# Six seams between matmul stages: third slab, row sums, and low parts issued at other places

**Profiler page.** The page is one execution under the profiler, slowest core; times in us unless marked ns, Lnnn a source line. Parts: engine busy times, 40 slices in busy tenths (PEclk is TensorE's granted clock), DMA queues, the critical chain, the costliest instruction groups (busy, mean ns, idle before and its releaser), DMA issues.

```text
span 1989.5 us, 27336 instructions
## 1 busy us (share of the span) xinstructions
PE 1933.3 (97%) x11328; PEld 1532.2 (77%) x11328; DVE 1169.2 (59%) x1961; ACT 772.8 (39%) x1135; POOL 0.2 (0%) x4
## 2 busy tenths in 40 slices
PE   8999999999999989999999999999999999999998
PEld 5677778788888866587888888777777678888887
DVE  4347567656564488767565654467677565343344
ACT  5765545413232321454232323444455544232231
POOL 0000000000000000000000000000000000000000
PEclk9999989999999989999999999999999999999999
DMA  6112211454554234414554533211111123232311
GB/s 255 59 48 85 107 34 62 170 208 175 202 189 156 88 98 135 133 65 151 198 197 184 211 148 106 88 64 66 64 65 65 43 86 109 102 106 85 106 64 43
DMA packets 42420, 229.94 MB, mean 116 GB/s; under 512 B 6388, under 2 KB 9492, under 8 KB 16824
## 3 DMA queue, kind: packets, MB, share of 16 engines
q1 hardware_dynamic: 41336, 226.59, 32.3%
q10 hardware_dynamic: 960, 1.60, 0.2%
HBM read 217.38 MB, written 2.11 MB: 110 GB/s over the span
## 4 chain that ended last, share of the span: by engine, by line
PE 89%; DVE 5%; ACT 4%; issue 2%; DMA 0%; DVEq 0%; ACTq 0%
PE ps L664 22%; PE ps L666 21%; PE ps L665 21%; PE ps L1255 2%; PE ps L1434 1%; PE ps L1068 1%; PE ps L1090 1%; PE ps L1399 1%; DVE wl L2167 1%; PE ps L727 1%; ACT wh L141 1%; PE ps L729 1%; PE ps L728 1%; PE ps L1421 1%; PE ps L1074 1%
## 5 line engine op out<-in xcount | busy, mean ns | idle before, releaser
L664 PE MATMUL ps<-hh,wh 128*128 128x512 f32 x1232 | 504.6, 410 | 19.4 <-DVE cu L2676 8.1
L666 PE MATMUL ps<-hh,wl 128*128 128x512 f32 x1232 | 483.4, 392 | 0.0
L665 PE MATMUL ps<-hl,wh 128*128 128x512 f32 x1232 | 482.5, 392 | 0.0
L2167 DVE TENSOR_TENSOR wl<-raw,wh 128x2048 fp32r<-128x2048 f32 (+2 forms) x187 | 340.1, 1825 | 148.1 <-ACT wh L141 148.1
L141 ACT ACTIVATE wh<-raw 128x2048 fp32r<-128x2048 f32 (+1 forms) x168 | 282.8, 1689 | 335.4 <-PE ps L666 229.9
L664 PEld LDWEIGHTS ps<-hh,wh 128*128 128x128 f32 x1232 | 233.4, 189 | 79.8 <-issue 17.4
L666 PEld LDWEIGHTS ps<-hh,wl 128*128 128x128 f32 x1232 | 232.6, 189 | 50.0
L665 PEld LDWEIGHTS ps<-hl,wh 128*128 128x128 f32 x1232 | 233.5, 190 | 46.8 <-issue 3.4
L2293 DVE SCALAR_TENSOR_TENSOR xT<-ps,mod,xT 128x512 f32<-128x512 f32 (+1 forms) x88 | 61.2, 700 | 144.1 <-PE ps L666 135.6
L664 PE MATMUL ps<-ffnHh,wh 128*128 128x512 f32 x240 | 93.4, 389 | 0.0
L665 PE MATMUL ps<-ffnHl,wh 128*128 128x512 f32 x240 | 93.4, 389 | 0.0
(11 more groups left out here) (484 smaller groups left out, 2911.2 us busy)
## 6 DMA issues: line engine op xcount, KB each, us to landing
raw<-in_m SPq DMA_DIRECT2D x64, 1024.0 KB, 4.9
raw<-in_ada SPq DMA_DIRECT2D x48, 1024.0 KB, 4.9
raw<-in_ffn SPq DMA_DIRECT2D x32, 1024.0 KB, 6.9
raw<-in_hin SPq DMA_DIRECT2D x20, 1024.0 KB, 4.9
raw<-in_win SPq DMA_DIRECT2D x10, 1024.0 KB, 7.1
raw<-in_cin SPq DMA_DIRECT2D x8, 1024.0 KB, 5.1
cus<-cu SPq DMA_DIRECT2D x112, 66.0 KB, 2.0
raw<-in_cw SPq DMA_DIRECT2D x4, 1024.0 KB, 5.1
```

Of the source, the lines that this page charges most:

```text
L664: pe.e.matmul(out, wh[:, k, c], xh(k), start=i == 0, stop=False)
L665: pe.e.matmul(out, wh[:, k, c], xl(k), start=False, stop=False)
L666: t = pe.e.matmul(out, wl[:, k, c], xh(k), start=False, stop=i == n - 1)
L2167: t = dve.e.tensor_tensor(P.WL[p % NSPLIT][:, k, :], P.raw[n % NRAW][:, k, :], P.WH[p % NSPLIT][:, k, :].bitcast(F32), ALU.subtract)
```

**Timings so far.**

- median of 3 runs: 1991.0 us (1987.86 to 1991.13)
- the profiled execution: 1991.39 us
- its span, first to last instruction: 1989.5 us
- PE busy / DVE busy / ACT busy: 97% / 59% / 39% of the span
- share of the chain that ended last: PE 89%, DVE 5%, ACT 4%, issue 2%
- mean granted clock of TensorE: 0.99 of full speed (2.4 GHz)

**Reference program.**

```python
x = x + y @ w_out                          # end of the first block's mixer
h2 = rms_norm(x, norm2_w)                  # seam "ffn"
x = x + square(relu(h2 @ ffn_w1)) @ ffn_w2
mod = silu(c) @ ada_w[i] + ada_b[i]        # sh1, sc1, g1, sh2, sc2, g2, for i = 0, 1
h = rms_norm(x, norm1_g) * (1 + sc1) + sh1 # seams "conv" (i = 0) and "hgrn" (i = 1)
u = a * sigmoid(gate)                      # a, gate = split(h @ w_in); conformer
y = silu(layer_norm(conv31(u))) @ w_out
x = x + g1 * y
h = rms_norm(x, norm2_g) * (1 + sc2) + sh2 # seams "m0" and "m1"
x = x + g2 * square(relu(h @ mlp_w1)) @ mlp_w2
out = rms_norm(x, final_g)                 # seam "final"
```

**Change tried.** Four edits, in code that orders instructions. Nothing is computed in another way, and no instruction of work is added or removed.

1. `pe_last`: the first half's row sum stands before step 3 (of 8) of block 6's second half, where it stood before step 4, and its spread before step 1 of block 7's second half, where it stood before step 3. At "ffn", with 4 steps, the row sum goes from the start of block 7's second half to before the last step of block 6's; the spread stays last.
2. `act_ffn`, `dve_ffn`: the split of the third slab stands ahead of the first Relu and the first square, where it stood behind the elementwise work of chunks 0 and 1 (and on DVE behind the first two `junk` instructions too).
3. `act_conv`, `dve_conv`: the split of the third slab stands ahead of `gate(0)`, with the Sigmoid table loaded ahead of it; on DVE it stood inside block 0's taps.
4. `dve_hgrn`, `dve_roots`: at "m1" the two low parts of the slab m11 0 stand behind the first half's residuals and behind its root; they stood among the six column blocks before.

```diff
-    pe_half(pe, P, BEFORE[after] + (6,), 1, slab, 0, late[0], need, xh, xl, order, {4: row} if long else {})
-    pe_half(pe, P, BEFORE[after] + (7,), 1, slab, 1, late[1], need, xh, xl, order, {3: root} if long else {0: row})
+    pe_half(pe, P, BEFORE[after] + (6,), 1, slab, 0, late[0], need, xh, xl, order, {3: row})
+    pe_half(pe, P, BEFORE[after] + (7,), 1, slab, 1, late[1], need, xh, xl, order, {1: root} if long else {})
...
     act.load_table(ACT.Abs_reciprocal_sqrt)
+    act_slab(act, P, (name + "1", 1))
     for s in FFN_STEPS:
         if s[0] == "up":
-            act_slab(act, P, (name + "1", s[1]))
+            if s[1] > 1:
+                act_slab(act, P, (name + "1", s[1]))
...
     def gate(j):
-        act_slab(act, P, ("cin", j))
+        if j > 1:
+            act_slab(act, P, ("cin", j))
...
+    act.load_table(ACT.Sigmoid)
+    act_slab(act, P, ("cin", 1))
...
     residual(7, 0)
+    if name == "m1":
+        dve_slab(dve, P, ("hout", 3), 0)
     root(0)
+    if name == "m1":
+        dve_slab(dve, P, ("hout", 3), 1)
...
     L = ("ffn", "m0", "m1").index(name)
+    dve_slab(dve, P, (name + "1", 1))
     for x, s in enumerate(FFN_STEPS):
         if s[0] == "up":
-            dve_slab(dve, P, (name + "1", s[1]))
+            if s[1] > 1:
+                dve_slab(dve, P, (name + "1", s[1]))
...
-    dve_slab(dve, P, ("cin", 0))
+    dve_slab(dve, P, ("cin", 1))
     gate(0)
...
-            if k == (22 if j == 0 else 28) and j < 6:
+            if k == 28 and 0 < j < 6:
                 dve_slab(dve, P, ("cin", j + 1))
...
     for c in range(6):
-        if c in (2, 4):
-            dve_slab(dve, P, ("hout", 3), c // 2 - 1)
         dve_residual(dve, P, ("hout", c), c, lambda c: mcol(P, 1, 2, c))
```

**Predicted.** PE, busy 97% of 1989.5 us, was taken as the bound. The terms 0.36 + 2.31 + 0.70 + 3.40 + 0.08 - 1.56 - 0.06 gave +5.2 us on 1991.0: 1996.2 us, range 1991.0 to 1999.0.

**Effect.** About level: a run takes 0.28% more time than it did.

| | before | changed |
|---|---|---|
| median of 10 runs each | 1989.85 us (1986.86 to 1994.21) | 1995.69 us (1991.74 to 1998.24) |
| ratio changed / before | | 1.0028, 95% interval 1.0016 to 1.0039 |
| the profiled execution | 1991.39 us, span 1989.5 | 1997.06 us, span 1995.3 |

The change makes the kernel slower by 5.6 us (0.0028 x 1990; interval 3.2 to 7.8). The forecast was +5.2 us.

What follows compares the result with a forecast made beforehand.

Steps and rivals of the forecast that it cites:

- Chunk 4: PE starts it sooner, released by ACT's Relu: gain of 1.13 us at "ffn"; at "m1" +0.08 us.
- the seam "ffn": With 15 instead of 12 matmuls between row sum and spread, PE's next matmul is 0.36 us later.
- "m1": Moved low parts bring sums 1.92 us sooner; less 0.36 us for three more matmuls, PE gains 1.56 us at the seam.
- Chunk 6 at "ffn": Slab w3 is issued and lands 3.74 us later: new wait of 3.4 us, chunk 6 late by 2.31 us.
- At "m0": Same late slab: a wait of 3.5 us at chunk 6, but a loss of only 0.70 us.
- The clock behind the new waits: Low clock behind chunk 6's waits at "ffn" and "m0": 1.70 us each, 3.40 us; each could cost 0 to 2.6.
- The row at 362 us: Profile row before the change: a 2.02 us stop at "ffn" was free, the clock staying at 1.00.
- (3): Rival: no wait at chunk 6, so chunk 4's gains stand alone: -5.1 us, 1985.9 us; chance 0.08.
- (1): Rival: the clock falls behind only one of chunk 6's new waits: +3.5 us, 1994.5 us; chance 0.22.
- (2): Rival: the clock falls behind neither of chunk 6's new waits: +1.8 us, 1992.8 us; chance 0.12.
- (4): Rival: a longer low clock, 2.6 us behind each new wait: +7.0 us, 1998.0 us; chance 0.08.
- (5): Rival: the sooner spread starts the next stage sooner; would need an idle PE at 690.35; adds nothing to any case.

Runs made afterwards that it cites:

- the fill: The changed kernel with 14 matmuls of 128x512 that nobody reads put on PE ahead of chunk 6 at "ffn" and "m0": 1988.67 us.
- edit 2 alone: The kernel before with only the third slab's split moved ahead, at "ffn" and "m0": 1994.76 us, ratio 1.0029.
- the reductions first: The changed kernel with the first two reductions of "ffn" and "m0" put on DVE ahead of the third slab's low part: 1982.12 us, ratio 0.9960.
- edit 1 alone: The kernel before with only the two lines of `pe_last` changed (sooner row sum and spread): 1990.29 us, ratio 1.0006.
- whose convolution is filled: The changed kernel, first reductions ahead of the third slab, sooner row sum undone at "ffn", 33 unread matmuls in the convolution's wait: 1979.04 us, ratio 0.9949.

**Why the prediction was right, step by step.**

**Chunk 4, the seam "ffn", "m1" without the clock: right.** Chunk 4 waits 0.91 us for the Relu and gains 1.10 us (1.13 forecast). The row sum of "ffn" costs 0.31 (0.36). At the seam "m1" the step is -1.52 to -1.53 in the four versions that have it without a low clock (-1.56), and chunk 4 there waits 0.91 us in place of 0.81, for the Relu, and costs 0.14 to 0.18 (0.08). These followed from durations of rows laid end to end.

**Chunk 6 at "ffn": right to 0.2 us.** Forecast: landing 7.02 us after the issue and a wait of 3.4 us. Measured: 367.90 - 360.81 = 7.09, and 3.29. **At "m0"** the landing took 924.55 - 916.52 = 8.03 us where 7.1 was put in, and the wait became 4.22 instead of 3.5. That the landing takes as long each time was an assumption, and here it was off by 0.9 us. At "m0" it took 7.07 us in the profile with the fill and 8.39 in the one with edit 2 alone.

**The clock behind the new waits: right in kind, too small.** The step put 1.70 us on each, from the one case of before that fell. It was 2.98 and 2.84, together 2.4 us more. 1.70 us was the price of a 2.0 us stop; the new ones are longer, and the prediction's own upper end (2.6 us, from the convolution) was the nearer row. The Trainium skill (TensorE: Matmul & The Clock Gate, What's actually happening) calls throttled the default that activity releases. The traces agree: the clock fell behind each of the four stops at chunk 6 that two profiles show, and with the fill in them behind none. The row at 362 us, which the prediction held against the rule, was no rule of its own: of the five profiles with this stop of 2.02 us two lost 1.6 us behind it and three nothing, and behind the like stop at "m0" the clock fell in four of five.

**"m1": right mechanism, and a low clock on top.** The row sum's wait fell from 2.77 to 1.24 us, but in this execution the clock fell behind it, 1.72 us, and the stage started no sooner. **The convolution:** forecast 0, step -0.73. It is the clock again: in the 16 us behind the wait the mean is 0.88 where it was 0.84, which is 16 x 0.04 = 0.64 us.

**Why the sum came out all the same.** The edited places gave +9.4 us in the profile against +5.3 forecast, and the medians +5.8. What lies between them is low clocks that come and go between executions. The ten profiles, one of each kernel told of here, show how often the clock fell in or just behind some of PE's stops:

| stop | place | clock fell behind it |
|---|---|---|
| 0.9 us | chunk 4 of "ffn" and "m0", third slab first | 0 of 10 |
| 0.9 to 1.2 us | row sum of "m1", low parts later | 1 of 6 |
| 1.8 us | the mixer, at 94 us, not edited | 5 of 10 |
| 2.0 us | chunk 4 of "ffn" and "m0", as before | 6 of 10 |
| 2.8 to 3.1 us | row sum of "m1", as before | 3 of 4 |
| 3.1 us | the mixer, at 250 us, not edited | 4 of 10 |
| 3.2 to 4.6 us | chunk 6 of "ffn" and "m0" | 4 of 4 |
| 8.1 to 8.3 us | convolution | 9 of 9 |

The profile of before had no low clock at "ffn" and "m1", where by the counts an execution of that kernel often pays 1.6 and 1.1 to 2.3 us. That lowers the difference of the medians below that of the edited places in the two profiles. I read it so from the counts; in the timed executions it isn't shown place by place.

Their mean granted clock points the same way. It is 0.9910 over the 10 of the changed kernel, 0.9913 over 22 and 0.9918 over 27 of the kernel before, where 0.001 is some 2 us, stretches in which PE stands still counted in; the filled kernel has 0.9941 over 11. So the change takes away nearly as much low clock as it brings, some 1 us apart. Without the low clock (new behind chunk 6 and "m1", old at "m0" and shorter in the convolution), the steps of the table sum to 9.4 - 2.98 - 2.84 - 1.72 + 1.70 + 0.73 = +4.3 us. By these numbers the loss of 5.8 us in the medians is mostly waits, with little low clock on balance.

It was luck for the forecast too. It made the profile of before its base as if its low clocks were fixed, and priced the new ones 2.4 us too low; the two errors run against each other.

**The rivals.** (3), no wait at chunk 6, fell: it needed a landing within 3.6 us of the issue, and that took 7.1 and 8.0. But it was the right picture of what an earlier issue gives: with the reductions first the steps are those that it added up, and the time 7.8 us below before. (1) and (2) are not what the two profiles with these stops show; some of the timed executions (the fastest took 1991.74 us) may have been such cases. (4), a longer low clock, was nearer to the price in the profile (2.6 each) and had a sum that was too high, for the reason above. (5) added nothing, as edit 1 alone shows.

**What to carry to other kernels.**

Before moving a step ahead on an in-order engine, list what stands behind it on that engine and follow each of those to the queue that waits for it. Here two reductions that nobody on PE waits for held a load, and PE stopped for that load 12 us later. Where a stop of TensorE as long as those filled here (3.3 to 8.3 us) can't be avoided, matmuls that nobody reads can be put into it: they don't shorten the wait, and the time behind it comes back. The fills here were 128x512; no run tried narrower ones. A single profile's low clock, or its lack, behind a stop of about 2 us is no base for a sum; compare several.

**What the runs showed of the hardware.**

That a stop's second price can be nearly as large as the first: 3.29 and 4.22 us of standing still cost 2.98 and 2.84 us more behind them. For the convolution's 8.26 us it was 1.9 (16 x 0.12, from the last window of the changed kernel). And that it isn't fixed: this stop in code that nobody edited, here in the changed kernel,

```profile
250.39 0.50 PE L664 MATMUL ps<-hh,wh 128*128 128x512 f32 x1 [3.07 <-DVE hl L2651]
```

cost nothing in this profile, and in 4 of the 10 two low stretches followed it, 3.2 us together. Executions of one kernel differ by several us: 1991.74 to 1998.24 in the changed kernel, whose mean granted clock was 0.993 in the fastest and 0.989 in the slowest. The version whose stops at chunk 6 are gone and whose convolution is filled kept within 2.1 us over 5 executions, the one without that fill within 2.6.

And that a stop isn't needed. In all ten profiles the clock also fell in the middle of 32 matmuls of 7 columns in the mixer, with PE shown as busy throughout and its last stop of over 0.75 us some 13 us back or more; here in the changed kernel:

```profile
269.50 4.32 PE L1143 MATMUL ps<-mms,mqn 128*128 128x7 f32 x32
...
270.00:272.00 2.00, 2.00 (x20) 2.00 (x19) 0.91 (x6) 0.60 (x2) 0.00 (x0) 1.00 0.00 0
272.00:274.00 2.00, 2.00 (x12) 2.00 (x12) 0.14 (x2) 0.00 (x0) 0.00 (x0) 0.61 0.00 0
```

So a page on which PE is busy doesn't say that its clock is high.
